# Wider rows for the branch products, later split slots and smaller x loads in a hybrid attention block

## The chip, the cores and the metric

The kernel runs on all 8 cores of one Trainium2 chip. Each core computes 64 of the 512 latent tokens of the output; no data is exchanged between the cores, and each reads all the weights it needs from HBM. The metric is the device time in microseconds of the slowest core. A trace shows one execution; times in it are counted from the first instruction of a core.

## The reference, cut to what matters

One layer normalises x (512 tokens) and a context (256 tokens), modulates both, and projects them with one matrix `w_in` to the inputs of two attention branches and of their gates. Each branch's heads are multiplied by a SiLU gate and then merged:

```
h   = rmsnorm(x, norm_g) * (1 + scale) + shift         # shift, scale, gate from silu(c) @ w_ada
z   = h @ w_in + b_in      # c_q, c_kv, k_pe, gate_a, q_s, k_s, v_s, gate_b, mg_a, mg_b
y_a = (a_heads * silu(gate_a)) @ w_ba                  # 1024 -> 2048
y_b = (b_heads * silu(gate_b)) @ w_bb                  # 1024 -> 2048
out = (sigmoid(mg_a) * y_a + sigmoid(mg_b) * y_b) @ w_o
x   = rmsnorm(x + gate * out, final_g)
```

All is float32. Keys and values of branch A come from a compressed row of 512 per token, which all 768 tokens need; branch B needs the keys and values of a window of 320 tokens and of the context.

## The kernel before, in words

**The stream.** All weights are cut into 303 units of 128 x 1024 numbers (512 KB) and read in one fixed order, `STREAM`: first the units of "shift" and "scale" with those of "ckv" between them, then "gate", "kpe", "cq", then "ks", "vs" among the units of the gates and queries, then "mg" (the merge gates), "wb" and "wa" (the two branch matrices, 4 chunks of 512 features with 4 units each) and "wo" (4 chunks of 8 units). SyncE's program (SP) issues the loads in this order, line 560. A unit is loaded into a slot of a ring, and SP waits until TensorE has used the slot's last tenant (lines 548 to 559). Slots 0 to 11 are in the ring from the start. Others are born later, when what lay in their place is dead: `BORN` (line 259) gives the unit from which on they stand at the head of the ring, and `assign` (line 264) works out the slots. Slots 12 to 15 lie where `w` holds the split copies of key and value units; they can be filled only when TensorE has ended the last "vs" unit, number 152 (line 552).

**The other orders.** `plan` writes down for each unit which stages TensorE, ScalarE and VectorE do after it (`PE_AT`, `ACT_AT`, `DVE_AT`); every engine walks the units in order and waits on semaphores.

**The start.** SP issues two small loads, then x in four groups of four of its sixteen feature tiles, `x_main` (640 tokens) and `x_rest` (128 tokens) apart (lines 564 to 567), then the units. ScalarE squares each tile when its group has landed (line 963), TensorE sums the squares (lines 775 and 776), and after the norm the products of shift and scale begin (line 618).

**The branch products.** A unit of "wb" or "wa" holds two tiles k of 128 input features with 512 output features each. For each k TensorE makes two matmuls of 64 tokens x 256 features (line 641): the first 256 features go to rows 0 to 63 of a PSUM bank, the second 256 to rows 64 to 127. "wo" is made in the same way. Other products, such as the merge gates, take rows of 512 features instead, with even k in rows 0 to 63 and odd k in rows 64 to 127 (line 645), so that the two halves have to be added afterwards.

**The merge.** VectorE multiplies a chunk's two row halves by the sigmoid gate, for "wb" into `mT`, for "wa" into `y_add`, and then adds `y_add` to `mT` (lines 1412 to 1430). TensorE transposes each merged chunk four units after its last unit (stage `m_T`, line 924), VectorE copies the result to `m_F` (line 1444), and "wo" waits for it four tiles at a time (line 638).

Of the kernel before, what the change touches and what calls it, by code (L numbers as in the profile page):

```python
# [22 lines left out]
ALU = mybir.AluOpType  # L23
# [232 lines left out]
REST_AREAS, KEY_AREA, LATE_AREA = (16, 17, 18), 19, 20  # L256
ALL_RAWS = 21

BORN = {100: REST_AREAS, AT["vs", 0, 3] + 12: (12, 13, 14, 15), Q0 + 57: (KEY_AREA,), Q0 + 51: (LATE_AREA,)}

LAST = {16: Q0 + 18, 17: last_unit("uq", 0) - 1, 18: last_unit("uq", 2) - 1}

# [38 lines left out]
def build(nc, ins, out_d):  # L301
    es = ExitStack()
    with es:
# [62 lines left out]
        x_own = at("x_own", 98.75, [P, 4, HALF])  # L366
        twins = at("twins", 178.75 + 42.5, [P, P])
        y_out = at("y_out", 111.75, [P, HALF])
        y_add = at("y_add", 150.75, [P, HALF])
        m_F = at("m_F", 146.75, [P, KT, OWN])  # L370

        B0 = 178.75
# [20 lines left out]
        k2_hi = at("k2_hi", S0 + 6, [P, KEYS], F32R)  # L393
        k2_lo = at("k2_lo", S0 + 8.25, [P, KEYS], F32R)
        prob = at("prob", S0, [P, 2, TOK])
        mT = at("mT", S0, [P, 4, HALF])
        rows_hl = at("rows_hl", B0 + 33, [2 * ROW_MAX, N], F32R)
        rows_raw = at("rows_raw", B0 + 35, [2 * ROW_MAX, N + ROW_MAX])
        sel = at("sel", B0 + 42.25, [2 * ROW_MAX, ROW_MAX], F32R)
# [41 lines left out]
            return [sem(n) for n in names.split()]  # L441

        raw_full = [sem(f"raw_full{s}") for s in range(ALL_RAWS)]
        x_in = [sem(f"x_in{i}") for i in range(4)]
        hi_done, lo_vector, lo_pool, w_used, kv_used = sems("hi_done lo_vector lo_pool w_used kv_used")
        c_in, rows_in, const_in, uk_in, uv_in, late_in, stored = sems("c_in rows_in const_in uk_in uv_in late_in stored")
        rows_hi, rows_ready, rows_spread, rows_out, final_spread = sems("rows_hi rows_ready rows_spread rows_out final_spread")
# [97 lines left out]
        @block.sync  # L545
        def _(sp):
            def load(u):
                last = tenant(slot(u), u)
                if last is not None:
                    wait_tenant(sp, last)  # L550
                elif slot(u) in (12, 13, 14, 15):
                    sp.wait_ge(*done_of("vs", 0))
                elif slot(u) in REST_AREAS:
                    sp.wait_ge(*done_of("kpe", 0))
                elif slot(u) == KEY_AREA:
                    sp.wait_ge(k2_ready, GROUPS)
                    sp.wait_ge(swa_s, SWA_TILES)
                elif slot(u) == LATE_AREA:
                    sp.wait_ge(k2_ready, GROUPS)
                sp.dma_start(raw_of(u), ins["stream"][u]).then_inc(raw_full[slot(u)], 16)  # L560

            sp.dma_start(cT, ins["cT"]).then_inc(c_in, 16)
            sp.dma_start(columns, ins["columns"]).then_inc(c_in, 16)
            for g in range(4):
                ks = slice(4 * g, 4 * g + 4)
                sp.dma_start(x_main[:, ks, :], ins["x_main"][:, ks, :]).then_inc(x_in[g], 16)
                sp.dma_start(x_rest[:, ks, :], ins["x_rest"][:, ks, :]).then_inc(x_in[g], 16)
            for u in range(U_END):
                load(u)
                if u in CONSTS_AT:  # L570
                    dst, name = ((mats[:, :], "mats"), (turns[:, :], "turns"), (turns_own[:, :], "turns_own"),
                                 (mask_f[:, :], "mask"), (twins[:, :], "twins"))[CONSTS_AT.index(u)]
                    sp.dma_start(dst, ins[name]).then_inc(const_in, 16)
            sp.wait_ge(y_final, 1)
            sp.dma_start(out_d[:, 2:4, :], x_own[:, 2:4, :]).then_inc(stored, 16)
            sp.wait_ge(stored, 2 * 16)
# [22 lines left out]
        def _(pe):  # L599
# [7 lines left out]
            def chunk_unit(u, kind, c, a):  # L607


                bank = bank_of(kind, c)  # L610
                if kind in ADA_KINDS:
                    if a == 0:
                        if CHUNK_NO[kind, c] >= 2:
                            pe.wait_ge(*chunk_read(*CHUNKS[CHUNK_NO[kind, c] - 2]))
                        pe.wait_ge(silu_ready, 1)
                    pe.wait_ge(raw_full[slot(u)], fills(u))
                    for k in range(4):
                        ins_ = mm(ps[32 * k:32 * k + 2, bank, 0:HALF], silu_c[:, 4 * a + k, :], raw_of(u)[:, k * HALF:k * HALF + HALF],  # L618
                                  start=a == 0, stop=a == 3)
                    return ins_  # L620
                if kind == "uq" and a == 0:

                    pe.wait_ge(*((uq_out, 1) if c == 2 else (ks_roped, 2)))
                elif kind != "uq" and a == 0 and CHUNK_NO[kind, c] >= 2:
                    pe.wait_ge(*chunk_read(*CHUNKS[CHUNK_NO[kind, c] - 2]))
                if a == 0:
                    pe.wait_ge(*{"uq": (cq_F_out, 1), "wb": (swa_out, GROUPS), "wa": (tb_free, TB_NO["mla_out", 0] + 1)}.get(kind, (h_own, KT)))
                pe.wait_ge(raw_full[slot(u)], fills(u))
                biased = (kind, c) in BIAS_NO
                if biased and a == 0:  # L630
                    pe.wait_ge(rows_ready, 1)
                    spread(ps[0:OWN, bank, :], BIAS_NO[kind, c], stop=False)
                tokens = {"uq": cq_F, "wb": b_F, "wa": a_F, "wo": m_F}.get(kind, own)
                for k in (2 * a, 2 * a + 1):
                    if kind in ("wb", "wa", "wo"):

                        if kind == "wo" and k % 4 == 0:
                            pe.wait_ge(tb_free, TB_NO["m_T", k // 4] + 1)
                        for half in range(2):
                            col = k % 2 * N + half * HALF  # L640
                            ins_ = mm(ps[OWN * half:OWN * half + OWN, bank, 0:HALF], tokens[:, k, :], raw_of(u)[:, col:col + HALF],  # L641
                                      start=k == 0, stop=k == 2 * UNITS_OF[kind, c] - 1)
                        continue
                    row = OWN * (k % 2)
                    ins_ = mm(ps[row:row + OWN, bank, :], tokens[:, k, :], raw_of(u)[:, k % 2 * N:k % 2 * N + N],  # L645
                              start=k == 1 or (k == 0 and not biased), stop=k >= 2 * UNITS_OF[kind, c] - 2)
                return ins_
# [130 lines left out]
            for u, (kind, c, a) in enumerate(STREAM):  # L778
# [14 lines left out]
                for stage, i in PE_AT.get(u, ()):  # L793
# [124 lines left out]
                    elif stage == "gate_bc":  # L918
                        pe.wait_ge(gate_made, 1)
                        tb_start(stage, i)  # L920
                        for j in range(4):
                            ins_ = mm(tb[OWN * (j // 2):OWN * (j // 2) + OWN, j % 2 * P:j % 2 * P + P], gate_wide[:, 4 * i + j, :], ident[:, :], start=True, stop=True)
                        ins_.then_inc(tb_full, 1)
                    elif stage == "m_T":
                        pe.wait_ge(merged, i + 1)
                        tb_start(stage, i)
                        for j in range(2):
                            ins_ = transpose(tb[:, j * P:j * P + P], mT[:, i, j * P:j * P + P], ident[:, :])
                        ins_.then_inc(tb_full, 1)

                    elif stage == "y_sum":
                        pe.wait_ge(y_sq, i + 1)
                        pe.wait_ge(late_in, 16)
                        mm(ps[:, 0, 0:1], twins[:, :], out_ms[:, i:i + 1], start=i == 0, stop=i == 3).then_inc(y_sum, 1)

        @block.scalar
        def _(act):
# [22 lines left out]
            act.copy(sel[:, :], rows_raw[:, N:N + ROW_MAX]).then_inc(rows_hi, 1)  # L960

            for k in range(KT):
                act.wait_ge(x_in[k // 4], 32)
                if k >= SQS:
                    act.wait_ge(sq_summed, k - SQS + 1)
                act.activation(sq[:, k % SQS, 0:REST], x_rest[:, k, :], ACT.Square)
# [190 lines left out]
        def _(dve):  # L1157
# [65 lines left out]
            for u in range(U_END):  # L1223
                for stage, i in DVE_AT.get(u, ()):
# [187 lines left out]
                    elif stage in ("wb_out", "wa_out"):  # L1412

                        kind, read = stage[:2], (wb_read, wa_read)[stage == "wa_out"]
                        b, gate, m = bank_of(kind, i), merge_s(kind == "wb", i), mT[:, i, :]
                        dve.wait_ge(*done_of(kind, i))

                        after(steps[0])
                        if kind == "wa" and i:
                            dve.wait_ge(merged, i)  # L1420
                        for half in range(2):
                            rows = slice(OWN * half, OWN * half + OWN)
                            ins_ = tt((m if kind == "wb" else y_add)[rows, :], ps[rows, b, 0:HALF], gate[:, half * HALF:half * HALF + HALF], ALU.mult)
                            if half == 0:
                                edge(ins_)
                        ins_.then_inc(read, 1)
                        if kind == "wa":
                            dve.wait_ge(read, i + 1)
                            after(steps[0])
                            tt(m, m, y_add[:, :], ALU.add).then_inc(merged, 1)  # L1430
                    elif stage == "gate_wide":

                        dve.wait_ge(swa_out, GROUPS)
# [7 lines left out]
                        dve.tensor_copy(gate_bc[:, i, :], tb[:, 0:HALF]).then_inc(tb_free, 1)  # L1441
                    elif stage == "m_T":
                        dve.wait_ge(tb_full, TB_NO[stage, i] + 1)
                        dve.tensor_copy(m_F[:, 4 * i:4 * i + 4, :].rearrange("p (h j) n -> p h j n", j=2),
                                        tb[:, 0:4 * OWN].rearrange("p (j h n) -> p h j n", h=2, n=OWN)).then_inc(tb_free, 1)
                    elif stage == "wo_out":

                        b = bank_of("wo", i)
# [153 lines left out]
```

## Time and profile before

| what | value |
|---|---|
| median of 3 runs | 561.44 us (557.32, 561.44, 561.74) |
| the profiled execution's own time | 561.01 us |
| its span, from first to last instruction (slowest core) | 559.5 us |
| spans of the 8 cores | 551.3 to 559.5 us |
| busy: TensorE matmul, VectorE, ScalarE, GpSimd | 514.8, 205.3, 136.0, 60.2 us |
| moved by DMA | 172.2 MB, mean 308 GB/s |
| weight loads of 512 KB | 280 + 23 |
| median from issue to landing of such a load | 15.9 and 11.9 us |

PE is TensorE's matmul, PEld its weight load, DVE VectorE, ACT ScalarE, POOL GpSimd, SP SyncE, which issues most DMAs ("SPq" is its queue). L641 is line 641 of the kernel. A busy PE is not PE at its peak, since the ends of matmuls are modelled; one float32 matmul stands as two records.

### The profile page before, as it was taken

To read this page: it belongs to the slowest core of one execution; us is meant where nothing else is said; L and a number is where in the kernel's file an instruction comes from. 1 tells how busy PE (TensorE), PEld (TensorE's weight loads), DVE (VectorE), ACT (ScalarE), POOL (GpSimd) and SP (SyncE) were. 2 spreads that over 40 slices of the span, in tenths; PEclk is the share of its full clock that TensorE was granted. 3 is DMA by queue.
4 is the path that set the end of the run, shared out by engine and by line. 5 is a ranking of instruction groups with operands and counts; after the bars stand their busy time and mean duration, and the time that the engine had idled before them with its cause. 6 is when DMAs were issued, how large, how long until landed. Compare 5 with 4: busy or idle time off the path is not lost.

```text
span 559.5 us, 9735 instructions; the slowest of 8 cores (551.3 to 559.5 us)
## 1 busy us (share of the span) xinstructions
PE 514.8 (92%) x3390; PEld 310.6 (56%) x3390; DVE 205.3 (37%) x373; ACT 136.0 (24%) x275; POOL 60.2 (11%) x69
## 2 busy tenths in 40 slices
PE   0896999999999999999999999989999999999864
PEld 0452565655558566656666455444656456786432
DVE  1019344444425240242124545873424602242111
ACT  2553222222123132121112334441323111000011
POOL 0005344333310011111110000000000000000000
PEclk9997999999999999999999999995999999999998
DMA  7999999999999999998896999999998799999993
GB/s 154 329 340 329 325 320 323 336 315 319 333 321 325 332 333 311 335 294 258 281 321 205 305 325 343 311 325 341 327 302 314 243 309 341 331 322 332 328 325 152
DMA packets 46638, 172.20 MB, mean 308 GB/s; under 512 B 5440, under 2 KB 5952, under 8 KB 45824
## 3 DMA queue, kind: packets, MB, share of 16 engines
q1 hardware_dynamic: 45936, 166.46, 91.3%
q10 hardware_dynamic: 656, 5.12, 2.8%
q8 instruction: 29, 0.48, 0.4%
q14 instruction: 17, 0.14, 0.1%
HBM read 171.04 MB, written 0.52 MB: 307 GB/s over the span
## 4 chain that ended last, share of the span: by engine, by line
PE 74%; DMA 16%; DVE 3%; issue 2%; SPq 2%; ACT 2%; ACTq 0%; DVEq 0%
PE ps L645 18%; DMA raw<-in_stream 14%; PE ps L641 8%; PE ps L670 8%; PE ps L695 5%; PE ps L618 5%; PE ps L696 4%; PE ps L757 3%; PE ps L769 3%; PE ps L775 3%; PE ps L683 2%; DMA x_rest<-in_x_rest 2%; PE ps L914 1%; PE ps L820 1%; PE ps L894 1%
## 5 line engine op out<-in xcount | busy, mean ns | idle before, releaser
L645 PE MATMUL ps<-raw,own 128*64 128x512 f32 x420 | 106.3, 623 | 0.0
L618 PE MATMUL ps<-raw,small 128*2 128x256 f32 x768 | 54.9, 389 | 5.9 <-DMA raw<-in_stream 5.9
L670 PE MATMUL ps<-w,main_hi 128*128 128x512 f32 x160 | 53.6, 416 | 0.0
L585 POOL TENSOR_TENSOR w<-raw,w 128x448 fp32r<-128x448 f32 x17 | 27.6, 1624 | 195.7 <-ACT w L951 195.7
L645 PEld LDWEIGHTS ps<-raw,own 128*64 128x64 f32 x420 | 25.8, 139 | 39.0 <-issue 37.2
L695 PE MATMUL ps<-main_hi,w 128*128 128x320 f32 x128 | 37.8, 318 | 0.0
L670 PEld LDWEIGHTS ps<-w,main_hi 128*128 128x128 f32 x160 | 27.9, 190 | 15.2 <-issue 10.7
L641 PE MATMUL ps<-raw,m_F 128*64 128x256 f32 x232 | 29.6, 386 | 6.4 <-DMA raw<-in_stream 6.2
L696 PE MATMUL ps<-main_hi,w 128*128 128x256 f32 x128 | 35.1, 281 | 0.0
L1173 DVE TENSOR_TENSOR w<-raw,w 128x576 fp32r<-128x576 f32 x17 | 13.5, 793 | 56.9 <-ACT w L951 56.9
L775 PE MATMUL ps<-sq,ones 128*128 128x512 f32 x32 | 18.3, 655 | 16.0 <-ACT sq L967 16.0
L618 PEld LDWEIGHTS ps<-raw,small 128*2 128x2 f32 x768 | 13.9, 83 | 34.0 <-issue 26.4
L670 PE MATMUL ps<-w,main_lo 128*128 128x512 f32 x80 | 31.7, 396 | 0.0
L951 ACT CAST w<-raw 128x1024 fp32r<-128x1024 f32 x17 | 17.8, 1048 | 49.1 <-DMA raw<-in_stream 49.1
L695 PEld LDWEIGHTS ps<-main_hi,w 128*128 128x128 f32 x128 | 24.0, 188 | 5.0 <-issue 4.9
L641 PEld LDWEIGHTS ps<-raw,m_F 128*64 128x64 f32 x232 | 16.3, 136 | 17.7 <-issue 13.1
L696 PEld LDWEIGHTS ps<-main_hi,w 128*128 128x128 f32 x128 | 24.5, 192 | 0.0
L992 ACT COPY ada_rows<-ps 128x256 f32<-128x256 f32 x24 | 8.9, 373 | 51.3 <-PE ps L618 51.3
L1147 ACT ACTIVATE e<-x_own 128x256 f32<-128x256 f32 x4 | 1.7, 418 | 78.5 <-DVE x_own L1456 78.5
L695 PE MATMUL ps<-main_lo,w 128*128 128x320 f32 x64 | 20.0, 312 | 0.0
L820 PEld LDWEIGHTS ps<-small,ada_rows 128*128 128x128 f32 x96 | 14.6, 201 | 8.7 <-issue 7.3
L696 PE MATMUL ps<-main_lo,w 128*128 128x256 f32 x64 | 18.0, 281 | 0.0
(249 smaller groups left out, 817.7 us busy)
## 6 DMA issues: line engine op xcount, KB each, us to landing
raw<-in_stream SPq DMA_DIRECT2D x280, 512.0 KB, 15.9
more_raw<-in_stream SPq DMA_DIRECT2D x23, 512.0 KB, 11.9
x_main<-in_x_main SPq DMA_DIRECT2D x4, 1280.0 KB, 15.4
w_uk<-in_w_uk ACTq DMA_DIRECT2D x1, 2048.0 KB, 13.6
w_uv<-in_w_uv ACTq DMA_DIRECT2D x1, 2048.0 KB, 12.4
x_rest<-in_x_rest SPq DMA_DIRECT2D x4, 256.0 KB, 18.2
turns<-in_turns SPq DMA_DIRECT2D x1, 512.0 KB, 15.2
x_own<-in_x_own ACTq DMA_DIRECT2D x1, 512.0 KB, 9.9
```

The source lines that it names most:

```text
L585: g.tensor_tensor(lo, x, f(hi), ALU.subtract).then_inc(lo_pool, 1)
L618: ins_ = mm(ps[32 * k:32 * k + 2, bank, 0:HALF], silu_c[:, 4 * a + k, :], raw_of(u)[:, k * HALF:k * HALF + HALF], start=a == 0, stop=a == 3)
L641: ins_ = mm(ps[OWN * half:OWN * half + OWN, bank, 0:HALF], tokens[:, k, :], raw_of(u)[:, col:col + HALF], start=k == 0, stop=k == 2 * UNIT ...
L645: ins_ = mm(ps[row:row + OWN, bank, :], tokens[:, k, :], raw_of(u)[:, k % 2 * N:k % 2 * N + N], start=k == 1 or (k == 0 and not biased), s ...
L670: ins_ = mm(ps[:, t, :], x, parts_of(u)[:, w_part, k % 2 * N:k % 2 * N + N], start=k == 0 and n == 0, stop=k == KT - 1 and n == 2)
L695: mm(ps[:, win + j, 0:WIN], lhs, x[:, k, 0:WIN], start=st, stop=sp_)
L696: ins_ = mm(ps[:, ctx + j, 0:CTX], lhs, x[:, k, CTX0:MAIN], start=st, stop=sp_)
L757: mm(slot[:, c0:c1], q[:, r, rows], k[:, r, c0:c1], start=r == 0 and n == 0, stop=False)
L769: ins_ = mm(ps[:, r, :], v[:, b, col], p[:, b, :], start=b == 0 and n == 0, stop=b == KB_MLA - 1 and n == 2)
L775: mm(ps[:, 0, :], ones[:, :], sq[:, k % SQS, 0:N], start=k == 0, stop=k == KT - 1)
L820: ins_ = mm(ps[:, bank, 2 * j:2 * j + 2], ada_rows[:, i % 2, j * P:j * P + P], pair, start=True, stop=True)
L951: act.copy(hi, x).then_inc(hi_done, 1)
```

## The change

Three edits. Slots 12 to 15 join the ring at unit 166 instead of unit 164, so that units 164 and 165 take the slots of units 151 and 152 and the four new slots take units 166 to 169. x is loaded in eight groups of two tiles, with a semaphore each. The products of "wb" and "wa" take the path that the merge gates take: rows of 512 features, even k in rows 0 to 63 and odd k in rows 64 to 127; their merge then works on 64 rows of 512, with two multiplications and one add for "wb", two and two for "wa". `mT` becomes one tile of 64 rows x 2048 in another place, and a merged chunk is transposed in four pieces instead of two. "wo" stays.

```diff
-BORN = {100: REST_AREAS, AT["vs", 0, 3] + 12: (12, 13, 14, 15), Q0 + 57: (KEY_AREA,), Q0 + 51: (LATE_AREA,)}
+BORN = {100: REST_AREAS, AT["vs", 0, 3] + 14: (12, 13, 14, 15), Q0 + 57: (KEY_AREA,), Q0 + 51: (LATE_AREA,)}
...
-        y_add = at("y_add", 150.75, [P, HALF])
+        y_add = at("y_add", 150.75, [OWN, 2, N])
...
-        mT = at("mT", S0, [P, 4, HALF])
+        mT = at("mT", B0, [OWN, D])
...
-            for g in range(4):
-                ks = slice(4 * g, 4 * g + 4)
+            for g in range(8):
+                ks = slice(2 * g, 2 * g + 2)
                 sp.dma_start(x_main[:, ks, :], ins["x_main"][:, ks, :]).then_inc(x_in[g], 16)
                 sp.dma_start(x_rest[:, ks, :], ins["x_rest"][:, ks, :]).then_inc(x_in[g], 16)
...
-                    if kind in ("wb", "wa", "wo"):
-
-                        if kind == "wo" and k % 4 == 0:
+                    if kind == "wo":
+
+                        if k % 4 == 0:
                             pe.wait_ge(tb_free, TB_NO["m_T", k // 4] + 1)
...
-                        for j in range(2):
-                            ins_ = transpose(tb[:, j * P:j * P + P], mT[:, i, j * P:j * P + P], ident[:, :])
+                        for j in range(4):
+                            ins_ = transpose(tb[:, j * OWN:j * OWN + OWN], mT[:, (4 * i + j) * P:(4 * i + j) * P + P], ident[0:OWN, 0:OWN])
...
-                act.wait_ge(x_in[k // 4], 32)
+                act.wait_ge(x_in[k // 2], 32)
...
-                        for half in range(2):
-                            rows = slice(OWN * half, OWN * half + OWN)
-                            ins_ = tt((m if kind == "wb" else y_add)[rows, :], ps[rows, b, 0:HALF], gate[:, half * HALF:half * HALF + HALF], ALU.mult)
-                            if half == 0:
-                                edge(ins_)
-                        ins_.then_inc(read, 1)
+                        edge(tt(m if kind == "wb" else y_add[:, 0, :], ps[0:OWN, b, :], gate, ALU.mult))
+                        tt(y_add[:, 1, :], ps[64:P, b, :], gate, ALU.mult).then_inc(read, 1)
+                        dve.wait_ge(read, i + 1)
+                        n = edge(tt(m, m, y_add[:, 1, :], ALU.add))
                         if kind == "wa":
-                            dve.wait_ge(read, i + 1)
-                            after(steps[0])
-                            tt(m, m, y_add[:, :], ALU.add).then_inc(merged, 1)
+                            after(n)
+                            tt(m, m, y_add[:, 0, :], ALU.add).then_inc(merged, 1)
```

## Rows read from the trace of the kernel before

**Rows 1.** The page: the span, and the DMA engines' busy tenths in 40 slices.

```profile
span 559.5 us, 9735 instructions; the slowest of 8 cores (551.3 to 559.5 us)
...
DMA  7999999999999999998896999999998799999993
```

**Rows 2.** Busy time by stretch; columns in the first row.

```profile
core 3: us, PE busy (x) PEld busy (x) DVE busy (x) ACT busy (x) POOL busy (x), PEclk, DMA share, GB/s
0.00:14.00 14.00, 0.00 (x0) 0.00 (x0) 2.54 (x7) 3.63 (x6) 0.20 (x4) 1.00 0.79 154
14.00:42.00 28.00, 25.96 (x107) 14.36 (x107) 1.60 (x1) 15.48 (x36) 0.00 (x0) 1.00 1.00 334
42.00:170.00 128.00, 121.37 (x907) 70.60 (x908) 60.84 (x102) 33.65 (x77) 46.69 (x57) 0.96 1.00 324
170.00:296.00 126.00, 125.00 (x773) 80.59 (x765) 39.17 (x63) 27.41 (x50) 13.29 (x8) 1.00 0.95 310
296.00:304.00 8.00, 8.00 (x68) 7.64 (x68) 3.62 (x8) 1.28 (x3) 0.00 (x0) 1.00 0.66 227
304.00:309.00 5.00, 5.00 (x24) 1.44 (x20) 0.00 (x0) 1.56 (x4) 0.00 (x0) 1.00 0.59 200
...
406.00:437.00 31.00, 29.72 (x179) 18.50 (x179) 10.10 (x19) 7.56 (x14) 0.00 (x0) 1.00 0.81 279
437.00:551.00 114.00, 106.10 (x797) 66.85 (x793) 29.59 (x63) 9.32 (x19) 0.00 (x0) 1.00 0.97 323
```

**Rows 3.** Waits over the whole span: TensorE's for loads; us, times, longest.

```profile
PE ps L641 <- DMA raw<-in_stream: 6.2, 12, 1.1
...
PE ps L618 <- DMA raw<-in_stream: 5.9, 11, 1.4
```

**Rows 4.** Waits of SP's queue: the ring's longest group, the split slots'.

```profile
SPq L478 <- PE ps L645: 163.9, 101, 7.2
...
SPq L552 <- PE ps L696: 8.1, 1, 8.1
```

**Rows 5.** SP's timeline and DMA issues: first and last x_rest, start, duration, us to landing.

```profile
2.43 0.43 SPq L567 DMA_DIRECT2D x_rest<-in_x_rest  x1
...
x_rest<-in_x_rest SPq DMA_DIRECT2D x1, 256.0 KB, 12.4
...
9.59 1.55 SPq L567 DMA_DIRECT2D x_rest<-in_x_rest  x1
...
x_rest<-in_x_rest SPq DMA_DIRECT2D x1, 256.0 KB, 21.5
```

**Rows 6.** TensorE's timeline: first and last of 32 sums of squares.

```profile
16.04 2.05 PE L775 MATMUL ps<-sq,ones 128*128 128x512 f32 x2 [16.04 <-ACT sq L967]
...
38.55 0.59 PE L776 MATMUL ps<-sq,ones 128*128 128x256 f32 x2
```

**Rows 7.** Unit 167: SP's issue, us to landing, and its product on TensorE.

```profile
305.23 1.88 SPq L560 DMA_DIRECT2D raw<-in_stream  x1
...
raw<-in_stream SPq DMA_DIRECT2D x1, 512.0 KB, 16.7
...
323.37 1.08 PE L645 MATMUL ps<-raw,own 128*64 128x512 f32 x4
```

**Rows 8.** TensorE's timeline: rows of 512, a transpose, rows of 256.

```profile
303.72 5.37 PE L645 MATMUL ps<-raw,own 128*64 128x512 f32 x24
...
509.39 0.44 PE L928 MATMUL ps<-mats,mT 128*128 128x128 f32 x2
...
513.73 3.67 PE L641 MATMUL ps<-raw,m_F 128*64 128x256 f32 x32
```

**Rows 9.** VectorE's timeline of the third wa chunk; then groups by form (busy, mean ns).

```profile
506.30 0.87 DVE L1423 TENSOR_TENSOR y_add<-ps,merge_hi 64x256 f32<-64x256 f32 x2
507.34 0.42 DVE L1430 TENSOR_TENSOR mT<-mT,y_add 128x256 f32<-128x256 f32 x1 [0.17 <-DVE y_add L1423]
...
L1178 DVE TENSOR_TENSOR zT<-ps,zT 64x512 f32<-64x512 f32 x1 | 0.7, 685 | 10.3 <-ACT zT L1053 10.3
```

**Rows 10.** Unit 278, the first wo chunk's last: its issue, us to landing.

```profile
L560 SPq DMA_DIRECT2D raw<-in_stream x1: 327/327/327, 499.9 to 499.9; - x1
...
DMA to landing us min/median/max: 14.3/14.3/14.3
```

More of the change, by code:

```diff
@@ L443, in build @@
         raw_full = [sem(f"raw_full{s}") for s in range(ALL_RAWS)]
-        x_in = [sem(f"x_in{i}") for i in range(4)]
+        x_in = [sem(f"x_in{i}") for i in range(8)]
         hi_done, lo_vector, lo_pool, w_used, kv_used = sems("hi_done lo_vector lo_pool w_used kv_used")
@@ L640, in chunk_unit @@
                             col = k % 2 * N + half * HALF
-                            ins_ = mm(ps[OWN * half:OWN * half + OWN, bank, 0:HALF], tokens[:, k, :], raw_of(u)[:, col:col + HALF],
-                                      start=k == 0, stop=k == 2 * UNITS_OF[kind, c] - 1)
+                            ins_ = mm(ps[OWN * half:OWN * half + OWN, bank, 0:HALF], m_F[:, k, :], raw_of(u)[:, col:col + HALF],
+                                      start=k == 0, stop=k == KT - 1)
                         continue
@@ L1414, in _ @@
                         kind, read = stage[:2], (wb_read, wa_read)[stage == "wa_out"]
-                        b, gate, m = bank_of(kind, i), merge_s(kind == "wb", i), mT[:, i, :]
+                        b, gate, m = bank_of(kind, i), merge_s(kind == "wb", i), mT[:, i * N:i * N + N]
                         dve.wait_ge(*done_of(kind, i))
@@ L1443, in _ @@
                         dve.wait_ge(tb_full, TB_NO[stage, i] + 1)
-                        dve.tensor_copy(m_F[:, 4 * i:4 * i + 4, :].rearrange("p (h j) n -> p h j n", j=2),
-                                        tb[:, 0:4 * OWN].rearrange("p (j h n) -> p h j n", h=2, n=OWN)).then_inc(tb_free, 1)
+                        dve.tensor_copy(m_F[:, 4 * i:4 * i + 4, :], tb[:, 0:4 * OWN].rearrange("p (k n) -> p k n", n=OWN)).then_inc(tb_free, 1)
                     elif stage == "wo_out":
```

## The prediction

> **What bounds the kernel now.** I read the page first, then the stretches, then who waited for whom, and last single loads. The page shows each DMA engine busy nine tenths or more in most slices of the span [rows 1]: this is a kernel of 303 weight loads of 512 KB, and TensorE's large busy share says little, because a matmul's end is modelled. The stretches [rows 2] divide it in three.
>
> First, 0 to 170 us. DMA moves 154 GB/s until 14 us, while the x loads start, and from then on its share is 1.00 at 324 to 334 GB/s. TensorE waits for weight loads eleven times here, 5.9 us in all, and nowhere else before the last stretch [rows 3]. So the loads set the time at which this stretch ends.
>
> Second, 170 to 437 us. No matmul waits for a load. TensorE and the softmax chains set the pace, and the loads are held by the ring: the DMA share falls to 0.95, to 0.66 and 0.59 around 300 us, and to 0.81 before 437 us [rows 2]. The one long wait of the load queue outside the ring's own turn is 8.1 us for the last "vs" product [rows 4].
>
> Third, 437 to 551 us: DMA share 0.97 at 323 GB/s, and TensorE waits for loads again, twelve times on the products of "wo" [rows 2, 3]. The loads run from a full queue and set the end; the last matmul follows the last load, and some 8 us of final norm and store come behind.
>
> So what the change does pays only if it brings forward the loads of the first stretch, the TensorE chain of the second, or the loads of the third.
>
> **x in eight groups.** The same 6 MB go out in 16 DMAs instead of 8. SP took 0.43 to 1.55 us for such an issue [rows 5], so eight more cost 3.4 to 12.4 us of SP. The first weight load is issued behind them; the x loads issued last, at 9.59 us, landed 21.5 us later, at 31.1 us [rows 5], so whatever is issued behind waits in a full queue anyhow: cost 0, and the other end is the excess if the queue ran dry, at most 12.4 us. The gain on TensorE's side is real: the sums of squares start at 16.04 us and end at 39.14 us [rows 6]. The first x_rest landed at 2.43 + 12.4 = 14.8 us [rows 5]; half of it in half the time gives some 9 to 10 us, 4 to 5 us earlier. The end is bounded by the last x piece at 31.1 us plus two of the sixteen steps (23.1 / 16 = 1.44 us each): 34 us, against 39.14. So TensorE starts its weight products 4 to 5 us earlier, and then waits longer for loads, whose bytes, order and rate are the same. I take 0, because the loads' row is full (1.00) from 14 us. The bounds: a gain of up to 14 x (334 - 154) / 334 = 7.5 us, if smaller pieces made the first 14 us as fast as the next; a loss of 12.4 us as above.
>
> A rule stands against smaller pieces. Trainium skill, "DMA: Bandwidth & Descriptors", section "Bandwidth": transfers should be batched to at least 1 MiB; its table (one core, GpSimd's queue) has 341 GB/s at 1 MB and 138 at 64 KB, and x_main goes from 1280 to 640 KB, x_rest from 256 to 128 KB. This trace has 512 KB loads that run at 323 GB/s over 114 us [rows 2], so from a full queue I see no such loss.
>
> **The split slots two units later.** Slots 12 to 15 are free only when TensorE has ended the last "vs" product (unit 152). Now the load of unit 164 is the first into them, and SP stands 8.1 us before it [rows 4]. With the change, units 164 and 165 go into slots whose units are done or split by then, and 166 meets the wait, which stays as long. Behind it on SP stand only later loads. Two loads of 512 KB, 2 x 524 KB / 324 GB/s = 3.2 us of transfer, move into the idle DMA time of 0.34 x 8 + 0.41 x 5 = 4.8 us between 296 and 309 us [rows 2]. Who waits for them? The tightest unit after the gap, 167, was issued at 305.23, landed 16.7 us later at 321.9, and its product began at 323.37 [rows 7]: 1.4 us to spare. So nothing waits: I take 0; the bounds are 0 and a gain of 3.2 us. Later units keep their distance in the ring.
>
> **Rows of 512.** A unit of a branch product has two token columns: now 2 x 2 matmuls of 256 columns, then 2 of 512, each pair in the two column groups side by side. The price per unit is in the trace for both: 24 records of the 512 form are 6 units in 5.37 us, 0.90 each; 32 records of the 256 form are 4 units in 3.67 us, 0.92 each [rows 8]. Over 32 units 0.7 us, in TensorE time that stands ahead of loads: 0.
>
> VectorE pays. The two multiplications of a chunk cost 0.87 us and the add 0.42 us [rows 9]. A 64x512 operation out of PSUM costs 0.685 us [rows 9]. A wb chunk becomes 2 x 0.685 + 0.17 for its own wait + 0.685 = 2.2 us (before 0.87); a wa chunk has one more wait and add: 3.1 us (before 1.46). The add between SBUF tiles is not in the trace at 64x512: between 0.42 (half as wide) and 0.685; I take the upper one, the same shape. For wb nothing is near: its sums are needed in wa, 4 chunks later. For wa the place is the transposes m_T, which wait for the sum. The third chunk's multiplications began at 506.30 and its transposes at 509.39, in their place in TensorE's order [rows 9, 8]: 3.09 us, against 3.1 plus a semaphore. So the third and fourth chunks come some 0.1 to 0.4 us late, under 1 us together. The four smaller transposes and the copy of the same 128x256 behind them cost about the same. This is hidden by the load lead: a load issued at 499.88 landed 14.3 us later, at 514.2, and is the last unit of the first wo chunk, computed from 516.5 on, the end of the last row of [rows 8] less one unit [rows 10]: 2.3 us to spare, which shrink to nothing soon after, when the loads lead. Without that cover the cost is 1 us.
>
> **The sum** is 0: no term reaches what sets the end. The profiled execution has 559.5 us of span and 1.5 us around it, 561.0; the median of the three runs is 0.4 us above that, and they spread over 4.4 us. As nothing is to move, I take the mean of these four executions, 560.4 us.
>
> **Rivals.**
> Start (faster): if the first stretch were TensorE's, busy 121.4 of 128 us there and waiting for loads only 5.9 us [rows 2, 3], the 4 to 5 us earlier start would be carried to the end: 560.4 - 4.2 = 556.2. Against: the loads' full row. Chance 0.13.
> Gap (faster): if some core's TensorE did wait for the loads behind the gap (1.4 us of spare is little, and the span is that of the slowest of eight cores), up to 3.2 us come back: 557.2. Chance 0.08; with Start together 553.0, 0.03.
> Merge (slower): if VectorE's 4 x 1.64 = 6.6 us more in wa all came between the sums and m_T, less the 2.3 us of spare, the end would move by 4.3 us: 564.7. It decides from the point where a wa chunk on VectorE takes over 3.1 us. Against: VectorE works beside the next chunk's matmuls. Chance 0.06.
> Pieces (slower): each of the eight extra x loads costs its shortest issue, 0.43 us, on the transfer too: 3.4 us, 563.8. In the Trainium skill's words this is the batching rule above; I see it borne out by nothing here but the slow first 14 us. Chance 0.04.
> That the change doesn't do what it says is part of the forecast: the wide rows don't shorten TensorE's work.
>
> **Numbers.** Forecast "no change" 0.66, 557.5 to 562.5 by the spread of the runs. The range 555.0 to 564.5 takes in Start, Gap and most of Merge and Pieces. A difference under 1% (5.6 us) is about what can't be told from none: faster by over 1% 0.08 (Start and Gap together, and the upper bound of the first 14 us), slower 0.05 (Merge with a longer add, Pieces towards its bound), within 0.87.
>
> **What would show it.** In the changed profile: squares starting near 10 us and ending near 34, with more waits for loads on the shift and scale products; the first stretch of loads still ending near 170 us; the DMA share between 296 and 309 us higher, with the 8.1 us wait still there; branch units at 0.9 us; wa chunks on VectorE near 3.1 us; 437 to 551 us unchanged. Wrong would be a last load that lands over 4 us earlier than 551, or an m_T that TensorE waits for by over 2 us a chunk.

## The result, and the profile after

The changed kernel takes 563.55 us (median of 20 runs; the kernel before beside it 560.91). The ratio is 1.0058, with a 95% interval of 1.0038 to 1.0077: slower by 0.6%. The ratios here leave out some executions in a slower state that kernels fall into now and then; the medians in us do not. The forecast was no change, 560.4 us, with 0.66 for 557.5 to 562.5. The time lies inside the range of 555.0 to 564.5, but the kernel did move, and close to the time of the rival Pieces (563.8), which had a chance of 0.04.

The page of the slowest core, which answers to [rows 1]:

```profile
span 562.2 us, 9515 instructions; the slowest of 8 cores (551.8 to 562.2 us)
...
DMA  7999999999999899998999999999987899999993
```

The fastest core is where it was (551.3 before, 551.8 now); the slowest is 2.7 us later. The DMA slices look as full as before. The stretches, which answer to [rows 2] (the last two columns are the DMA engines' busy share and GB/s):

```profile
core 2: us, PE busy (x) PEld busy (x) DVE busy (x) ACT busy (x) POOL busy (x), PEclk, DMA share, GB/s
0.00:14.00 14.00, 2.46 (x4) 1.36 (x5) 2.54 (x7) 5.38 (x10) 0.20 (x4) 1.00 0.77 155
14.00:42.00 28.00, 21.98 (x78) 11.40 (x76) 0.43 (x1) 13.38 (x30) 0.00 (x0) 1.00 0.99 316
42.00:170.00 128.00, 121.31 (x895) 69.79 (x899) 61.93 (x101) 33.68 (x77) 47.29 (x57) 0.93 0.99 324
...
296.00:304.00 8.00, 8.00 (x54) 4.13 (x51) 3.86 (x9) 1.75 (x3) 0.00 (x0) 1.00 1.08 294
304.00:309.00 5.00, 5.00 (x39) 4.84 (x40) 2.05 (x6) 0.00 (x1) 0.00 (x0) 1.00 0.85 277
...
437.00:551.00 114.00, 105.36 (x667) 56.92 (x667) 41.21 (x72) 9.32 (x19) 0.00 (x0) 1.00 0.97 321
```

One row has lost: from 14 to 42 us the engines are as busy as before (0.99 against 1.00) and move less, 316 GB/s against 334. The busy share counts the time that packets take, not their bytes. The gap at 296 to 309 us has filled, as forecast (a share over 1 can stand in a short stretch, since a packet counts whole where it starts), and the last stretch is as it was.

SP's timeline of the x loads (start, duration; the last row is four weight loads) and the landing time of the x_rest loads, which answer to [rows 5]:

```profile
2.44 0.43 SPq L567 DMA_DIRECT2D x_rest<-in_x_rest  x1
...
9.59 2.21 SPq L567 DMA_DIRECT2D x_rest<-in_x_rest  x1
...
18.99 1.49 SPq L567 DMA_DIRECT2D x_rest<-in_x_rest  x1
20.52 5.62 SPq L560 DMA_DIRECT2D raw<-in_stream  x4
...
L567 SPq DMA_DIRECT2D x_rest<-in_x_rest x8: 432/1054/2213, 2.4 to 19.0; - x8
...
DMA to landing us min/median/max: 7.9/14.5/17.3
```

An issue takes 0.43 us at first and up to 2.21 us later on, so the first weight load leaves SP at 20.52 us (11.18 before). The last x_rest lands at 18.99 + 17.3 = 36.3 us; before, the last one landed at 31.1 us.

It is not so on every core. Four answers of the DMA view for 1 to 45 us of four cores: the core's span, then the median from issue to landing of its x_rest loads:

```profile
core 0 of [0, 1, 2, 3, 4, 5, 6, 7], span 561.0 us
x_rest<-in_x_rest SPq DMA_DIRECT2D x8, 128.0 KB, 14.5
...
core 1 of [0, 1, 2, 3, 4, 5, 6, 7], span 551.8 us
x_rest<-in_x_rest SPq DMA_DIRECT2D x8, 128.0 KB, 10.7
...
core 2 of [0, 1, 2, 3, 4, 5, 6, 7], span 562.2 us
x_rest<-in_x_rest SPq DMA_DIRECT2D x8, 128.0 KB, 14.5
...
core 4 of [0, 1, 2, 3, 4, 5, 6, 7], span 551.9 us
x_rest<-in_x_rest SPq DMA_DIRECT2D x8, 128.0 KB, 11.0
```

The two cores whose x_rest loads took 14.5 us are the two slowest by span, and they set the time. From the landings of the weight loads on all eight cores (averaged): the first landed at 33.7 us (30.1 before), the 84th, the end of the first stretch, at 171.5 (168.5), and from there to the last landing it took 376.5 us (377.9). So the loss is made in the first 40 us, unevenly: averaged over the cores it is 3.6 us there, 3.0 at the 84th load and 1.5 at the last. The worst cores keep nearly all of it: cores 0 and 2 get their first load 7.7 us later than the mean of the other six, and their spans are 6.9 us longer. Which core is the slowest changes from one execution to the next: in the 19 that the ratio is taken from, each of seven cores was it at least once.

TensorE's waits for loads, which answer to [rows 3]:

```profile
PE ps L618 <- DMA raw<-in_stream: 6.8, 11, 1.5
PE ps L641 <- DMA raw<-in_stream: 6.6, 11, 1.6
```

They are nearly the same: TensorE follows the loads, later.

### The profile page after: what moved, and what is told of

Same layout as the page of the kernel before. It is cut to its first block, busy times and chain, and to the rows that moved or that the text cites. A ratio compares the mean times of both kernels' runs of the same rounds, so it can differ in the third digit from the quotient of the medians.

```text
span 562.2 us, 9515 instructions; the slowest of 8 cores (551.8 to 562.2 us)
## 1 busy us (share of the span) xinstructions
PE 514.9 (92%) x3270; PEld 300.0 (53%) x3270; DVE 215.5 (38%) x381; ACT 136.0 (24%) x275; POOL 60.7 (11%) x69
## 4 chain that ended last, share of the span: by engine, by line
PE 65%; DMA 18%; SPq 8%; DVE 4%; issue 3%; ACT 2%; DVEq 0%; ACTq 0%
PE ps L645 22%; DMA raw<-in_stream 15%; PE ps L670 7%; PE ps L695 5%; PE ps L696 4%; PE ps L618 4%; SPq L560 4%; PE ps L757 3%; DMA x_rest<-in_x_rest 3%; PE ps L769 3%; PE ps L683 2%; SPq L566 2%; PE ps L641 2%; PE ps L914 1%; PE ps L894 1%
## 5 line engine op out<-in xcount | busy, mean ns | idle before, releaser
L645 PE MATMUL ps<-raw,own 128*64 128x512 f32 x420 | 104.4, 613 | 0.0
L618 PE MATMUL ps<-raw,small 128*2 128x256 f32 x768 | 57.0, 400 | 6.9 <-DMA raw<-in_stream 6.8
L641 PEld LDWEIGHTS ps<-raw,m_F 128*64 128x64 f32 x232 | 16.6, 136 | 17.3 <-issue 12.7
L820 PEld LDWEIGHTS ps<-small,ada_rows 128*128 128x128 f32 x96 | 14.5, 201 | 9.1 <-issue 7.9
## 6 DMA issues: line engine op xcount, KB each, us to landing
x_rest<-in_x_rest SPq DMA_DIRECT2D x8, 128.0 KB, 14.5
```

The lines of the kernel that those rows point to most:

```text
L641: ins_ = mm(ps[OWN * half:OWN * half + OWN, bank, 0:HALF], m_F[:, k, :], raw_of(u)[:, col:col + HALF], start=k == 0, stop=k == KT - 1)
```

## Which edit costs it

The theory after the result was that x in eight groups holds the whole loss. The rivals were the wide rows with their merge, and the slots. Each edit alone, and the change without the eight groups:

> The kernel before with x in eight groups and nothing else of the change. Theory Pieces (the sixteen smaller x loads take longer than the eight, and the loads set the end of the first stretch): some 3 us slower than before, ratio 1.004 to 1.008, with the first 40 us of the cores at 265 to 300 GB/s instead of 284 to 305. Theory Merge (VectorE's longer merge of the branch products costs the time): same as before, ratio 0.998 to 1.002.

```diff
-            for g in range(4):
-                ks = slice(4 * g, 4 * g + 4)
+            for g in range(8):
+                ks = slice(2 * g, 2 * g + 2)
...
-                act.wait_ge(x_in[k // 4], 32)
+                act.wait_ge(x_in[k // 2], 32)
```

> The changed kernel with x back in four groups. Theory Pieces: the loss is gone, ratio to before 0.996 to 1.002, the first 40 us at 284 GB/s or more on every core. Theory Merge: still 1.004 to 1.008.

This is the changed kernel with the lines above put back.

> The kernel before with the branch products in rows of 512 alone. Theory Pieces: same as before, 0.998 to 1.002, since TensorE's units ahead of the loads have some microseconds to spare. Theory Merge: 1.004 to 1.008 slower.

This is the kernel before with the branch products, the merge and `m_T` of the change.

> The kernel before with the split slots two units later alone. Both theories: same, 0.997 to 1.001; loads 164 and 165 land some 5 to 12 us earlier and TensorE does not notice. A third one, Gap (a core's TensorE waits behind that gap): 0.994 to 0.997.

```diff
-BORN = {100: REST_AREAS, AT["vs", 0, 3] + 12: (12, 13, 14, 15), ...
+BORN = {100: REST_AREAS, AT["vs", 0, 3] + 14: (12, 13, 14, 15), ...
```

| kernel | us | ratio to the kernel before, 95% |
|---|---|---|
| eight groups alone | 563.75 | 1.0051 (1.0022 to 1.0081) |
| the change with four groups | 559.89 | 0.9974 (0.9947 to 1.0001) |
| wide rows alone | 560.97 | 0.9983 (0.9952 to 1.0014) |
| later slots alone | 560.65 | 0.9999 (0.9965 to 1.0034) |

Each ratio is to the kernel before, run beside it. That took 560.85, 560.59, 557.29 and 556.62 us in the four batches of runs of this document, on three chips, so kernels of different batches are compared by ratio.

The eight groups are the whole loss. They show the same unevenness, on other cores. Two answers of the stretch from 2 to 40 us, eight groups alone:

```profile
core 1: us, PE busy (x) PEld busy (x) DVE busy (x) ACT busy (x) POOL busy (x), PEclk, DMA share, GB/s
2.00:40.00 38.00, 25.38 (x80) 13.53 (x80) 2.32 (x5) 18.48 (x40) 0.00 (x0) 1.00 0.96 266
...
core 5: us, PE busy (x) PEld busy (x) DVE busy (x) ACT busy (x) POOL busy (x), PEclk, DMA share, GB/s
2.00:40.00 38.00, 22.43 (x56) 11.96 (x56) 2.32 (x5) 16.93 (x37) 0.00 (x0) 0.96 0.94 259
```

The others have 280 to 300 GB/s there; on the kernel before the eight cores have 284 to 305. Four groups are not quite even either. The change with four groups missed the 284 GB/s that was expected of every core, with 273 to 293, and the wide rows alone and the slots alone have single cores at 270 and 269. One core of the change with four groups:

```profile
core 1: us, PE busy (x) PEld busy (x) DVE busy (x) ACT busy (x) POOL busy (x), PEclk, DMA share, GB/s
2.00:40.00 38.00, 25.73 (x96) 14.00 (x96) 3.79 (x6) 18.70 (x41) 0.00 (x0) 1.00 0.98 273
```

What sets eight groups apart is how late the first weight load lands on the worst core: 40.7 us in the changed kernel and 41.0 in the eight groups alone, against 32.5 to 34.6 in the four kernels so far with four groups.

## What in the eight groups costs it: number, size, or place in HBM

Eight groups mean twice the DMAs, half the bytes in each, half the contiguous piece per partition (1 KB of x_rest, 5 KB of x_main), and twice the visits to each row of the HBM tensors, which are 8 KB (x_rest) and 40 KB (x_main) long. The next kernels separate these. First the same sixteen DMAs with the same pieces, but each group laid out by itself in HBM:

> The kernel before with x in eight groups, each group's numbers lying together in HBM (same 16 DMAs, same packets of 5 and 1 KB, no stride between partitions). Theory Pitch (pieces of 1 KB taken every 8 KB load HBM unevenly): the loss goes, 0.995 to 1.001. Theories Count (each DMA has a fixed price) and Packets (small packets are slow): still 1.003 to 1.008.

```diff
-                sp.dma_start(x_main[:, ks, :], ins["x_main"][:, ks, :]).then_inc(x_in[g], 16)
-                sp.dma_start(x_rest[:, ks, :], ins["x_rest"][:, ks, :]).then_inc(x_in[g], 16)
+                sp.dma_start(x_main[:, ks, :], ins["x_main"][g]).then_inc(x_in[g], 16)
+                sp.dma_start(x_rest[:, ks, :], ins["x_rest"][g]).then_inc(x_in[g], 16)
...
+        return v.reshape(P, 8, 2, -1).transpose(1, 0, 2, 3)
```

It took 559.32 us, ratio 0.9989 (0.9968 to 1.0009): no loss. The eight cores moved 299 to 308 GB/s from 2 to 40 us; the lowest of them:

```profile
core 2: us, PE busy (x) PEld busy (x) DVE busy (x) ACT busy (x) POOL busy (x), PEclk, DMA share, GB/s
2.00:40.00 38.00, 27.31 (x127) 14.93 (x127) 7.31 (x9) 20.68 (x44) 0.00 (x0) 1.00 0.98 299
```

SP's issues are shorter; its x_rest loads on core 0, the slowest (duration in ns, first and last start, then us to landing), and TensorE's last sum of squares:

```profile
L567 SPq DMA_DIRECT2D x_rest<-in_x_rest x8: 432/554/890, 2.4 to 11.0; - x8
...
DMA to landing us min/median/max: 5.5/11.6/16.4
...
33.07 0.59 PE L776 MATMUL ps<-sq,ones 128*128 128x256 f32 x2
```

So neither the number of DMAs nor the size of the pieces costs the 0.5%. (This run is on another chip than the eight groups alone, each beside the kernel before; runs on one chip follow below.) The rival Pieces had the time and not the reason: its price was one per DMA, and these are the same DMAs. Trainium skill, "DMA: Bandwidth & Descriptors", section "Bandwidth", advises batches of at least 1 MiB; here pieces of 640 and 128 KB from a full queue ran at 299 GB/s and more, so the measurement decides against size as the cause.

Next, the count again, by another route: four groups, each load cut into two halves of 64 partitions.

> The kernel before with four groups of x, each load cut into two by partitions: 16 DMAs as in the change, with the packets of 10 and 2 KB of before. Theory Count: 1.003 to 1.008 slower. Theories Packets and Pitch: as before, 0.998 to 1.002.

```diff
+                for rows in (slice(0, 64), slice(64, P)):
+                    sp.dma_start(x_main[rows, ks, :], ins["x_main"][rows, ks, :]).then_inc(x_in[g], 16)
+                    sp.dma_start(x_rest[rows, ks, :], ins["x_rest"][rows, ks, :]).then_inc(x_in[g], 16)
```

It took 567.58 us, 1.0121 (1.0087 to 1.0156). By itself this would speak for the count, but it is another effect: the loss is on every core alike, 218 to 242 GB/s from 2 to 40 us. One of them:

```profile
core 3: us, PE busy (x) PEld busy (x) DVE busy (x) ACT busy (x) POOL busy (x), PEclk, DMA share, GB/s
2.00:40.00 38.00, 19.58 (x52) 10.80 (x53) 2.32 (x5) 16.20 (x36) 0.00 (x0) 1.00 0.97 218
```

Its 10 KB packets took some 750 to 790 ns in the trace's DMA records, against 561 in the kernel before. Trainium skill, "SBUF — State Buffer", section "Door 1: The DMA port swizzle", says that partitions 0 to 63 reach half of the ports, with 196 GB/s measured there and 218 as the limit. The rates here, with loads of both halves in the queue, lie at that limit or up to 24 GB/s above it. That the ports are the reason is not shown. The experiment was a poor test of the count.

Two groups, to see whether fewer and larger loads gain:

> The kernel before with x in two groups: 4 DMAs, packets of 20 and 4 KB. All three theories: the x loads end sooner, 0.994 to 1.000, though TensorE's sums begin some 6 us later, which the loads of the first stretch cover. If the start of TensorE mattered instead: 1.005 or more.

The edit is `range(2)` with `slice(8 * g, 8 * g + 8)`. It took 561.62 us, 1.0016 (0.9986 to 1.0046), above the 0.994 to 1.000 that was expected, though the interval reaches into it. It also tells what bounds the first stretch. The first weight product, on core 1 here and on the core of [rows 6] in the kernel before:

```profile
42.88 2.34 PE L618 MATMUL ps<-raw,small 128*2 128x256 f32 x40
...
39.08 2.34 PE L618 MATMUL ps<-raw,small 128*2 128x256 f32 x40
```

On the mean of the eight cores it begins at 41.6 us, 4.5 later than before, while the first weight load lands at 28.5 us, 1.7 earlier. If TensorE's start alone set the end, the ratio would be 1.008; if the loads alone did, 0.997. Both lie outside the interval. TensorE no longer waits for a load on these products on six of the cores, and at most 1.1 us on the other two: the 5.9 us of [rows 3] were the slack, and with two groups they are used up.

Then which of the two tensors it is:

> The kernel before with x_main in eight loads (packets of 5 KB) and x_rest in four as before (2 KB). Theory Packets, by the packets of 1 KB: as before, 0.998 to 1.002; by those of 5 KB too, or Count (12 DMAs against 8): about half the loss, 1.002 to 1.004. Theory Pitch: as before or a quarter of the loss.

> The kernel before with x_rest in eight loads (1 KB pieces, one every 8 KB of HBM) and x_main in four as before. Theory Rest (the strided 1 KB pieces of x_rest are what costs): the whole loss, 1.003 to 1.007, with some cores under 280 GB/s over the first 40 us. Theory Both (any strided split costs): about half, 1.001 to 1.004.

```diff
-                sp.dma_start(x_main[:, ks, :], ins["x_main"][:, ks, :]).then_inc(x_in[g], 16)
+                if g % 2 == 0:
+                    ms = slice(2 * g, 2 * g + 4)
+                    sp.dma_start(x_main[:, ms, :], ins["x_main"][:, ms, :]).then_inc(x_in[g], 16)
```

(The diff is of the second, in its loop over eight groups; the first does the same to `x_rest`.) With x_main in eight the ratio is 1.0008 (0.9980 to 1.0037), with x_rest in eight 1.0032 (0.9999 to 1.0065). The second has uneven cores, 283 to 310 GB/s, none under the 280 that was expected of some, and its first weight load lands as late as 35.3 us. The two ran on different chips, and in time they are not clearly apart.

Then eight groups with x_rest alone laid out otherwise: each of its 8 KB rows padded to 8.5 KB, and its groups packed.

> The kernel before with x in eight groups, and x_rest's rows 8.5 KB apart in HBM instead of 8 KB (one unused tile of padding behind each row; it is not loaded). Theory Pitch (the power of two between rows is what costs): the loss goes, 0.997 to 1.002. Theory Scatter (pieces that don't lie together are what costs): still 1.003 to 1.007.

```diff
-        each = {"x_rest": x[:, :, 0:REST],
+        each = {"x_rest": np.concatenate([x[:, :, 0:REST], np.zeros((P, 1, REST), np.float32)], axis=1),
... (the rest of the line as before)
```

> The kernel before with x in eight groups, each group of x_rest lying together in HBM, x_main strided as in the change. Theory Rest: the loss goes, 0.997 to 1.001, the first 40 us at 285 GB/s or more on every core. Theory Both: about half the loss stays, 1.001 to 1.004.

Ratios 0.9997 (0.9970 to 1.0023) and 0.9999 (0.9964 to 1.0033). All cores moved 298 GB/s or more, and the first weight load landed at 29.9 us at the latest with padding (41.0 in the eight groups alone). x_main still comes in eight strided pieces there. On the same chip x_rest in eight loads with 8 KB rows, the run above, is slower by 2.0 us than the padded kernel and by 1.9 than the packed one (means; 95% 0.7 to 3.3 and 0.3 to 3.5). So x_rest's 1 KB pieces, 8 KB apart, are what costs. Theory Scatter falls too, as the padded pieces don't lie together either.

The last theory was that a row pitch that is a power of two is the cause, and so that 16 KB would be slow too. The eight groups as they were went to the same chip beside it:

> The kernel of the first experiment (x in eight groups alone, x_rest's rows 8 KB apart) beside the next two on one chip. Theory Pitch and theory Scatter: 1.003 to 1.008, packets of 1 KB near 80 ns. If the chip and not the layout made the padded run fast: 0.998 to 1.002 here.

> The kernel before with x in eight groups and x_rest's rows 16 KB apart in HBM (16 unused tiles behind each row, not loaded): a larger padding, but a power of two again. Theory Pitch: as slow as at 8 KB or slower, 1.003 to 1.010. A theory by which any padding helps: 0.997 to 1.002.

The edit is the padding above with 16 tiles of zeros instead of one. The theory fell: at 16 KB the ratio is 0.9969 (0.9938 to 1.0000), with 1 KB packets of 65 ns on average and the first weight load landed at 29.8 us (mean of the cores). The slowest rate among its cores:

```profile
core 7: us, PE busy (x) PEld busy (x) DVE busy (x) ACT busy (x) POOL busy (x), PEclk, DMA share, GB/s
2.00:40.00 38.00, 28.45 (x127) 15.65 (x127) 6.40 (x8) 21.39 (x44) 0.00 (x0) 1.00 0.99 295
```

At 8 KB on that chip it was 79 ns and 32.4 us, up to 36.8 on one core, in a trace of the longest of its 12 executions (563.61 us). Its ratio is 1.0018 (0.9985 to 1.0052), which by itself is not told from no change, and lies in the range of the rival by which the chip made the padded run fast. Set side by side on that chip, though, 8 KB rows are 2.7 us slower than 16 KB rows (means; 95% 0.8 to 4.6). So the layout makes a difference with the chip held fixed. Trainium skill, "DMA: Bandwidth & Descriptors", section "Latency and other measured facts", tells of copies between HBM tensors that are slow at power-of-two row pitches of 2 to 8 MiB, and advises padding by a few KiB or contiguous tiles. The pitch here is far smaller; padding by 0.5 KB and packing both took the loss away, and 16 KB was not slow.

The durations of the 1 KB packets in the first 45 us, from the trace's DMA records, mean of the cores:

| x_rest in HBM | ns for a 1 KB packet |
|---|---|
| 8 KB rows: the changed kernel, eight groups alone on two chips, x_rest in eight with x_main in four | 80, 82 and 79, 74 |
| 16 KB rows | 65 |
| 8.5 KB rows, two kernels | 61, 61 |
| groups packed, three kernels | 53 to 55 |

The 5 KB packets of x_main took 264 to 279 ns. The packets alone don't make the loss: 25 ns x 1,024 packets / 16 engines = 1.6 us, where the first weight load comes 3.6 us later on average. The late issue of that load doesn't make it either: with padding it leaves SP at 15.4 to 17.6 us, against 7.6 to 11.2 on the kernel before, and lands at 28.5 to 29.9, against 28.9 to 32.5. And why 8 KB rows are slow in some cores and 16 KB rows in none is open; no run here tells it.

**The whole change with x_rest laid out otherwise.** Both groups packed, and x_rest padded to 8.5 KB rows:

> The whole change with each of the eight x groups lying together in HBM. If the x layout is the only thing that made the change slower: 0.994 to 0.999, at or a little under the kernel before, by what the earlier runs of the parts gave together (0.9974 without the x groups, 0.9989 with packed groups alone).

> The whole change with x_rest's rows 8.5 KB apart. Theory Pitch: 0.994 to 1.000, some 0.006 to 0.010 under the change as it was. Otherwise 1.003 to 1.007.

The edits are those of the packed and the padded kernel above, on the changed kernel. They took 555.18 us, 0.9965 (0.9938 to 0.9991), and 554.53 us, 0.9952 (0.9923 to 0.9982): faster than the kernel before by under half a percent, where the change as it came is slower by 0.6%. The first page line of the packed one:

```profile
span 552.0 us, 9515 instructions; the slowest of 8 cores (549.3 to 552.0 us)
```

The cores lie within 2.7 us of each other in this execution (10.4 in that of the changed kernel). Over the executions the median of this spread is 4.8 us, against 10.6 in the changed kernel and 7.9 in the kernel before.

## Why the prediction was wrong, step by step

**What bounds the kernel**: right for the first stretch. Loads that land later are paid in the end (halves: the 84th load 6.6 us later, the time 7.0), and a TensorE that starts earlier gains nothing while the loads land as before (packed: first weight product at 33.4 us on the mean of the cores, against 37.1, and 0.9989). The slack of TensorE is limited, as two groups show.

**x in eight groups: cost 0.** This step failed. The term measured 563.75 - 560.85 = 2.9 us. It rested on "whose bytes, order and rate are the same". Bytes and order are; the rate is not. The DMA share of 1.00 was read as a rate that can't fall, and the 512 KB weight loads at 323 GB/s stood as the nearest row. The nearer rows were the x loads' own: 154 GB/s until 14 us, and a first x_rest of 256 KB that took 12.4 us to land. Even these tell only that such loads are slow, and not why: no sentence of the working asks where the pieces lie in HBM, and with the same sizes packed the 0 comes true (0.9989). That the range held is luck: its upper end, 564.5, came from Merge and Pieces, and neither is what happened. SP's part was sized rightly: the first weight load was issued 9.3 us later, within the 3.4 to 12.4. The step "whatever is issued behind waits in a full queue anyhow" is half true: the late issue costs nothing by itself (padding, above), but the load landed later, since what stood ahead of it took longer.

**The gain on TensorE's side**: squares forecast from 9 or 10 us to 34. They began at 11.54 us on the slowest core and ended at 40.3. Packed, they end at 33.07 + 0.59 = 33.7, as forecast, and the time still doesn't fall (0.9989). So the rival Start falls: its 4.2 us would be 0.9925, outside the interval.

**The slots: 0.** Right. The DMA share of the gap rose from 0.66 and 0.59 to 1.08 and 0.85, and the wait is still there, 6.5 us against the 8.1 of [rows 4]:

```profile
SPq L552 <- PE ps L696: 6.5, 1, 6.5
```

Alone the edit gives 0.9999 (0.9965 to 1.0034); the rival Gap, 3.2 us or 0.9943, falls.

**Rows of 512.** TensorE's four units of a wb chunk, VectorE's work for the second wa chunk (start, duration), and the transposes by form over 462 to 525 us (busy, mean ns, then idle before):

```profile
473.24 3.65 PE L645 MATMUL ps<-raw,b_F 128*64 128x512 f32 x16
...
500.67 0.68 DVE L1421 TENSOR_TENSOR y_add<-ps,merge_lo 64x512 f32<-64x512 f32 x1 [0.50 <-PE ps L645]
501.38 0.69 DVE L1422 TENSOR_TENSOR y_add<-ps,merge_lo 64x512 f32<-64x512 f32 x1
502.18 0.68 DVE L1424 TENSOR_TENSOR mT<-mT,y_add 64x512 f32<-64x512 f32 x1
502.96 0.68 DVE L1427 TENSOR_TENSOR mT<-mT,y_add 64x512 f32<-64x512 f32 x1
...
L928 PE MATMUL ps<-mats,mT 64*128 64x64 f32 x16 | 1.7, 229 | 0.4 <-DVE mT L1427 0.3
```

A unit took 3.65 / 4 = 0.91 us (forecast 0.90). The wa chunk took 502.96 + 0.68 - 500.67 = 2.97 us (forecast 3.1), and the add between SBUF tiles 0.68 us: the upper bound, which was taken, was the right one. TensorE waited for the merge 0.3 us in all (forecast under 1 us). The rival Merge, 4.3 us or 1.0077, lies outside the interval of the rows alone.

**The sum** lacks a small gain too. The change with four groups stands at 0.9974 (0.9947 to 1.0001), and with the loss taken away at 0.9952 and 0.9965, some 2 to 2.7 us below the kernel before. The rows and the slots were each put at 0, and each alone can't be told from 0, nor can the packed or padded x alone (0.9989 to 0.9999). Which of them brings the gain is not settled. The layout is a candidate, as the four groups of the kernel before are uneven too.

## What to carry to other kernels

A DMA share near 1.00 is not a fixed rate: here 0.99 went with 316 GB/s and 1.00 with 334. When a change cuts loads differently, price it by the rows of those very loads, with their rate and landing time, on every core, and ask where their pieces lie in HBM. Where a load takes a narrow slice of each row of an HBM tensor, try the tensor laid out by the slices that are loaded, or with padded rows; here the change went from 0.6% slower than the kernel before to 0.35% (packed) and 0.48% (padded) faster. And an earlier start of the engine that waits for loads gained nothing, while a late first load cost its core nearly all of its lateness.

## What was not expected of the hardware

- The same sixteen loads of 640 and 128 KB cost 2.9 us or nothing by where their 1 KB pieces lie in HBM: 8 KB apart, 82 ns a packet and 259 to 300 GB/s by core from 2 to 40 us; 8.5 KB apart, 61 ns and 298 to 305; 16 KB apart, 65 ns and 295 to 308; packed, 55 ns and 299 to 308.
- The loss falls on some cores and not on others, and not on the same ones in each trace (most on 0 and 2 in the changed kernel, on 1 and 5 in the eight groups alone). Neighbours share it: in the changed kernel cores 0 and 1, 2 and 3, 4 and 5, 6 and 7 moved 265 and 299, 275 and 292, 286 and 273, 284 and 288 GB/s from 2 to 40 us. The four sums are nearly equal, 559 to 572, against 585 to 591 in the kernel before and 601 to 609 packed. So every pair loses, and in three of the four one core bears most of it; why is not shown.
- Loads of 64 partitions, even in pairs that cover all 128, ran at 218 to 242 GB/s on all cores (284 to 305 in the kernel before).
